# The first token tile's expert weights: scattered while the experts run instead of while tokens are routed

### What is the reference?

```python
def peer(h, w_pq, k_sub1, k_sub2, u_exp, v_exp):
    q = (x @ w_pq).reshape(N, PEER_HEADS, 2, PEER_DQ_HALF)
    s1 = jnp.einsum('nhd,kd->nhk', q[:, :, 0], k_sub1)
    s2 = jnp.einsum('nhd,kd->nhk', q[:, :, 1], k_sub2)
    v1, i1 = lax.top_k(s1, PEER_TOPK)
    v2, i2 = lax.top_k(s2, PEER_TOPK)
    ...
    sc, pos = lax.top_k(cand, PEER_TOPK)
    idx = jnp.take_along_axis(cidx, pos, axis=-1)
    wts = jax.nn.softmax(sc, axis=-1)
    ...
    ub = jnp.take(u_exp, ib, axis=0)                  # (tokens, 8, 16, 2048)
    act = jax.nn.gelu(jnp.einsum('nhed,nd->nhe', ub, xb), approximate=False)
    vb = jnp.take(v_exp, ib, axis=0)
    return jnp.einsum('nhe,nhed->nd', wb * act, vb)
```

### What was edited?

GpSimd waits in the routing stage only until `d_wT` is cleared, and issues no scatter there. In the expert stage each of slots 0 to 127 has three scatters, of tiles 0, 1 and 2, in place of two. The waits that count scatters count three for each slot.

```diff
@@ route, block.gpsimd
             pool.wait_ge(s_clear, 16 * NZ)
-            pool.wait_ge(route_done, 1)
-            for s in range(SLOTS):
-                if s % TOPK == 0 and s > 0:
-                    pool.wait_ge(s_put, 16 * s)
-                put_weights(pool, d_wT, put_all, wt_all, s, s_put)
-            pool.wait_ge(s_put, 16 * SLOTS)
@@ experts, block.sync
                     for j in range(3):
                         sp.wait_ge(s_g[j], 16 * len(range(j, NKEY, 3)))
-                    sp.wait_ge(s_put, 16 * 2 * SLOTS)
+                    sp.wait_ge(s_put, 16 * ND * SLOTS)
                     for m in range(4):
                         load_pair(m)
@@ experts, block.gpsimd
                 if s < SLOTS:
-                    for t in range(1, ND):
+                    for t in range(ND):
                         if s % TOPK == 0 and s > 0:
-                            pool.wait_ge(s_put, 32 * s)
+                            pool.wait_ge(s_put, 16 * ND * s)
                         put_weights(pool, d_wT, put_all, wt_all, t * SLOTS + s, s_put)
```

### What does the profiler show before the change?

The page is one execution under the profiler, slowest core; times in us unless marked ns, Lnnn a source line. Parts: engine busy times, 40 slices in busy tenths (PEclk is TensorE's granted clock), DMA queues, the critical chain, the costliest instruction groups (busy, mean ns, idle before and its releaser), DMA issues. The chain is left out here.

```text
span 6200.8 us, 63131 instructions
## 1 busy us (share of the span) xinstructions
PE 5121.9 (83%) x22772; PEld 4059.5 (65%) x22772; DVE 3599.7 (58%) x3976; ACT 1575.2 (25%) x1858; POOL 2129.5 (34%) x1576
## 2 busy tenths in 40 slices
PE   6879999999978879896693109999999788888885
PEld 2337888888866337684382109999999566666664
DVE  5642211126662333212312957887777799999998
ACT  5643121222221111121110103332222232232222
POOL 0100000000001330000000676888888655555553
PEclk9999999999989989896596559999999899999998
DMA  8752332233323544321324229999999999999997
GB/s 301 264 176 86 104 100 90 91 104 114 109 87 138 190 167 163 122 93 69 118 93 187 21 19 397 380 389 371 378 373 383 369 393 392 393 399 392 394 392 291
DMA packets 462792, 1409.59 MB, mean 227 GB/s; under 512 B 98220, under 2 KB 188249, under 8 KB 377579
## 3 DMA queue, kind: packets, MB, share of 16 engines
q1 hardware_dynamic: 279902, 731.78, 32.8%
q0 software_dynamic: 155712, 635.75, 27.8%
q10 hardware_dynamic: 27072, 40.91, 1.9%
HBM read 1264.87 MB, written 144.49 MB: 227 GB/s over the span
## 5 line engine op out<-in xcount | busy, mean ns | idle before, releaser
L219 DVE TENSOR_TENSOR w_lo<-w_stage,w_hi 128x2048 fp32r<-128x2048 f32 x248 | 569.0, 2294 | 1471.9 <-ACT w_hi L215 1457.5
L224 PE MATMUL ps<-w_hi,act_hi 128*128 128x512 f32 x3040 | 1196.4, 394 | 45.8 <-DVE act_lo L1109 23.0
L225 PE MATMUL ps<-w_lo,act_hi 128*128 128x512 f32 x3040 | 1191.3, 392 | 0.0
L226 PE MATMUL ps<-w_hi,act_lo 128*128 128x512 f32 x3040 | 1191.0, 392 | 0.0
L1545 POOL DMA_INDIRECT d_wT<-wt_all,put_all x384 | 766.3, 1996 | 290.7 <-DVEq L1660 137.1
L215 ACT ACTIVATE w_hi<-w_stage 128x2048 fp32r<-128x2048 f32 x248 | 474.6, 1915 | 1524.3 <-PE ps L226 1419.3
L2000 DVE SCALAR_TENSOR_TENSOR acc<-v_ring,coef,acc 128x2048 f32<-128x2048 f32 x254 | 802.8, 3161 | 50.6 <-DMA v_ring<-v_exp,idx_all 37.0
L1880 PE MATMUL ps<-act_hi,x_hi 128*128 128x384 f32 x2048 | 694.1, 339 | 150.6 <-DVE x_lo L2005 148.2
L1880 PE MATMUL ps<-x_hi,cx_hi 128*128 128x512 f32 x1536 | 618.1, 402 | 216.3 <-DVE cx_lo L2010 176.7
L1952 ACT ACTIVATE x_hi<-x_stage 128x1024 fp32r<-128x1024 f32 x512 | 540.9, 1056 | 934.0 <-DMA x_stage<-u_turned 526.2
L2005 DVE TENSOR_TENSOR x_lo<-x_stage,x_hi 128x1024 fp32r<-128x1024 f32 x512 | 623.8, 1218 | 159.2 <-ACT x_hi L1952 159.1
(11 more groups left out here) (258 smaller groups left out, 5535.5 us busy)
## 6 DMA issues: line engine op xcount, KB each, us to landing
x_stage<-u_turned SPq DMA_DIRECT2D x256, 512.0 KB, 7.5
x_stage<-v_exp SPq DMA_DIRECT2D x256, 512.0 KB, 8.6
w_stage<-w_ada SPq DMA_DIRECT2D x96, 1024.0 KB, 4.8
w_stage<-w_in SPq DMA_DIRECT2D x96, 1024.0 KB, 5.2
gw<-d_g SPq DMA_DIRECT2D x256, 192.0 KB, 7.4
gw<-d_wT SPq DMA_DIRECT2D x256, 192.0 KB, 10.7
d_wT<-zero SPq DMA_DIRECT2D x12, 2048.0 KB, 28.3
d_g<-gob ACTq DMA_DIRECT2D x128, 192.0 KB
```

What stands on the lines that cost most here:

```text
L219: dve.tensor_tensor(w_lo[:, q % 2], w_in_st[:, q], w_hi[:, q % 2].bitcast(F32), ALU.subtract).then_inc(w_split, 1)
L224: pe.matmul(out, lhs[0], rhs[0], start=first, stop=False)
L225: pe.matmul(out, lhs[0], rhs[1], start=False, stop=False)
L226: return pe.matmul(out, lhs[1], rhs[0], start=False, stop=last)
```

### What were the times without the change?

| what | before |
|---|---|
| median of 3 runs (lowest to highest) | 6201.21 us (6190.89 to 6213.27) |
| the profiled execution, its span | 6202.39 us, 6200.8 us |
| busy TensorE, VectorE, ScalarE, GpSimd | 5121.9, 3599.7, 1575.2, 2129.5 us |
| scatters into `d_wT` (L1545) | 384, together 766.3 us of GpSimd |
| first and last scatter start | 3437.1 and 4850.2 us |
| expert stage: its first load is issued at | 3712.1 us |
| 3,800 to 4,300 us: TensorE, VectorE, GpSimd busy | 500.0, 412.2, 407.5 of 500 us |
| 4,300 to 4,860 us: the same | 511.8, 413.7, 470.2 of 560 us |

### Faster or slower?

The edit cost 3.1% of the run time.

| | before | after |
|---|---|---|
| median of 4 runs each | 6207.24 us | 6395.66 us |
| lowest to highest | 6190.89 to 6216.88 us | 6392.31 to 6400.64 us |
| ratio, 95% interval | | 1.0307 [1.0282, 1.0332] |

The changed kernel is 3.1% slower. The span of the changed kernel's profiled execution is 6395.2 us, 194.4 us more than before. The change took six lines out, so the scatter still stands at L1545, but the gathers are at L1833 (L1839 before), the multiply-add at L1994 (L2000), the dot product at L2011 (L2017), the split of the dense operand at L1999 (L2005).

What follows compares the result with a forecast made beforehand. GpSimd's issuing was taken to pace the expert stage's first half: 6,201 us, less 50 in routing, plus 202 to 279 for third scatters, gives 6,353 to 6,430 us; taken 6,395 us, range 6,330 to 6,460.

Steps and rivals of the forecast that it cites:

- Who sets the pace: Expert stage's first half: GpSimd is the fullest issuer, 1,080 of 1,140 us, so a third scatter per slot must stretch the loop.
- The price of a scatter: Slots 0 to 127: 1.85 us without company to 2.45 us with stretching beside VectorE; 128 slots cost 237 to 314 us.
- Waits absorbed: Expert stage's first half: about 35 us of GpSimd's waits for VectorE absorb part of the cost, net 202 to 279 us.
- The gain in routing: Routing stage's end: without scatters running on after VectorE's last weights, the stage ends about 50 us earlier.
- The second half: Second half of the experts: starts after the last scatter, limited by VectorE as before, no change.
- The way to the other side: Expert loop: GpSimd's stretch is slack, five instructions need 8.1 of 8.9 us per slot, 50 us won: 6,151 us; no chance given.
- the sign to read: Expert loop: a 0.96 us gather took 3.12 us beside a 2.35 us multiply-add, ending 0.87 us after it; speaks against slack.

### Why was the prediction right?

The prediction was 6,395 us (6,330 to 6,460), slower; measured were 6,395.7 us. The main cause: in slots 0 to 127 of the expert stage GpSimd issues gathers and scatters with hardly a real pause (54 us of waits in 1,140), and the third scatter of each slot lengthened this first half from 1,140 to 1,389 us, while the routing stage gave back only 52 us. Below, an undisturbed scatter is one that takes 1.57 us and a gather one that takes 0.96 us; what they take above that is the stretching; a split is VectorE's subtraction that makes `x_lo` for TensorE; "issue" gaps are the 0.30 us between one of GpSimd's instructions and the next. The terms, one by one:

- **Who sets the pace.** It said that GpSimd is the fullest issuer in slots 0 to 127, with about 54 us of real waits in 1,140 us, so that a third scatter per slot must stretch the loop. Right in its outcome: with tile 0 scattered nowhere, and so two scatters per slot, the first half took 1,129 us and the kernel 0.9908 of the time before; with three it took 1,389 us and the kernel 1.0307. With 64 added scatters in place of 128 the ratio was 1.0104, close to half way. It also said that TensorE is close behind; in the kernel before TensorE was just as full (1,084 of 1,140 us busy, and all of the time from 3,868 to 4,284 us, when GpSimd had 13 us of real waits). Which of the two set the pace before is not shown. With the third scatter it is: GpSimd had 12 us of real waits and TensorE waited 173 us for VectorE.
- **The price of a scatter.** It said 1.85 to 2.45 us each, 237 to 314 us in all, before waits are taken off. Measured: GpSimd's busy time and gaps in the first half grew by 245.5 + 43.5 = 289 us, 2.26 us for each of 128. About 1.87 us of it is the undisturbed scatter with its gap, most of the rest stretching: that grew from some 286 to 331 us, by 0.35 us a scatter and not by the 0.6 us of the mean before. It was right that it would be less, and the traces bear out its reason: VectorE's busy time stayed (879 and 877 us), and the scatters and gathers that began with VectorE idle, which do not stretch, rose from 153 of 509 to 331 of 637.
- **Waits absorbed.** It said 35 us, those for VectorE. Those shrank by 27 us only, from 33.2 to 6.6 us; but the waits for landed scatters, which the prediction did not count, shrank too, from 21.0 to 5.6 us. The sum is 42 us; two small misses with opposite signs. The first half grew by 248.5 us, inside the 202 to 279 us that were forecast.
- **The gain in routing.** It said 50 us, the time from VectorE's last weights to the end of the last scatter. Measured: 52.4 us, from 54.3 to 1.9 us between VectorE's last weights and the first gather. The 2 us beyond are what lay between the last scatter's end and the first gather, 4.2 us before, less the 1.9 us that are left now.
- **The second half.** It said no change; it is 1,350 against 1,347 us.
- **The way to the other side.** That was the thought that GpSimd's long indirect DMAs are slack which shows only because TensorE and the transfers pace the loop, so that three scatters would fit in at 8.1 us per slot. The changed kernel itself refutes it: its slots took 10.9 us each, TensorE waited, the DMA engines' share fell from 1.03 to 0.96, and yet the stretching grew to 331 us. 325 us of it lie in the 289 scatters and gathers that began inside a dot product, multiply-add or split of VectorE, 5 us in the 331 that began with VectorE idle. And with VectorE's dot products and multiply-adds cut to half their columns and all transfers kept, the stretching fell to 158 us and the kernel took 6,232.6 us.

That the scatters' small transfers cost the time is a different rival, and it is not borne out either: with two scatters per slot and, in place of the third, two plain 128-element writes by ScalarE's hardware queue, the kernel took 0.9873 of the time before, no more than without these writes (0.9908). A transfer that adds was not tried by itself; but a scatter begun with VectorE idle took 1.55 to 1.63 us in the changed kernel too.

That a gather beside a 2.35 us multiply-add took 3.12 us and ended 0.87 us after it was the sign to read. GpSimd's instruction did not go slower in proportion: its end followed that of VectorE's instruction, by 0.86 us (gathers) or 1.44 us (scatters) in the median of the changed kernel, nearly their whole undisturbed time, wherever in VectorE's instruction it had begun. One already under way when VectorE began was not held. The Trainium skill, "SBUF — State Buffer", section "Who interferes with whom", says that a VectorE instruction with two inputs in SBUF contends with a GpSimd instruction that reads SBUF. The trace agrees, with the 325 of 331 us of stretching just named, if the read is that of the index and weight columns, which no run here tries by itself. The same section reports that a tensor_tensor did not stall a DMA; here a scatter that started inside a 1.22 us tensor_tensor took 2.47 us, and the measurement decides for this kind of DMA.

What was lucky: the centre. The sum allowed 6,353 to 6,430 us, the two misses among the waits partly cancelled, and the moment of VectorE's last weights alone varied by up to 9 us between kernels with the same routing work on VectorE.

### What carries over to other kernels?

An engine that issues indirect DMAs has a capacity of its own, and it is read from its busy time plus its "issue" gaps, not from its share on the page: GpSimd was 34% busy over the span and had 95% of one loop. Before work is moved into a loop, look for the engine that has no real waits there; before it is moved out of a stage, see how much of it was already hidden: of 128 scatters in routing, 64 left no gap behind VectorE's work, and the gap at the end with all 128 was only 54 us. A price in a loop is the undisturbed duration plus the gap plus the time in which a neighbour holds it up, and the last part depends on how long the neighbour's instructions are and on how many of one's own begin inside them. With VectorE's long instructions halved, those that began in one stretched by 80 us in all and not 312 us, but more began in the split that had stayed as it was, and 71 us came back there (14 us before).

### What did the runs show of the hardware?

- 35 more 4-byte packets per us from a hardware queue did not slow a loop whose DMA engines were at a share of 1.03 (1.05 with them): 0.9873 [0.9853, 0.9894] against 0.9908 [0.9881, 0.9935].
- TensorE's granted clock fell with its waits: on average 0.98 of full speed (2.4 GHz) over the first half with two scatters per slot, 0.92 with three, where TensorE waited 173 us in 69 pieces of up to 7.4 us. Whether the lower clock cost time was not tried; TensorE, with these waits, did not set the pace.
- A GpSimd product of 600 columns, which adds 1.09 us when undisturbed, lengthened the first half nearly as much as a scatter of 1.87 us with its gap: from 1,129 us to 1,366 us, against 1,389 us. VectorE and the gathers stretched beside it (dot products 2,292 to 2,829 ns, gathers of `u_exp` 1,508 to 2,310 ns). Arithmetic on GpSimd beside VectorE's two-input work was dearer here than its duration.
- Not every VectorE instruction holds an indirect DMA up. In the routing stage of the kernel before, from 3,437 to 3,660 us, the 59 scatters that began inside a MAX8, FIND_INDEX8 or TENSOR_REDUCE took 1.56 us in the median, and at most 1.69 us; the 14 that began inside a 128x2048 TENSOR_TENSOR of the lines that write `hot` took 1.89 to 3.05 us.
